# The recurrent block of an eight-core encoder trunk: two gelu buffers per chunk, the recurrence written in place, and another order on ScalarE

**Trace summary.** One profiled execution on the slowest core, in us unless ns is written; L12 is line 12 of the kernel. 1 busy time (PEld: TensorE's weight loads), 2 busy tenths in 40 slices (PEclk: granted clock), 3 DMA queues, 4 the chain that ended last, 5 costly groups with the idle time before them and its releaser, 6 DMA issues.

```text
span 2661.3 us, 36762 instructions; the slowest of 8 cores (2639.7 to 2661.3 us)
## 1 busy us (share of the span) xinstructions
PE 2174.3 (82%) x13140; PEld 1145.5 (43%) x13366; DVE 1252.1 (47%) x1740; ACT 1085.0 (41%) x2156; POOL 408.9 (15%) x378
## 2 busy tenths in 40 slices
PE   2678677777477777998999999877739989999998
PEld 1334355555245653444444444422314444444444
DVE  5456565555254444874123213466757862133112
ACT  3434344444234444763114213466637751133111
POOL 1023133332510000000110110133420001100100
PEclk9799787788689998999999999888869999999999
DMA  9013353432250003004861460311050009832531
GB/s 204 10 17 36 43 93 66 79 58 56 17 159 1 1 1 111 1 1 63 114 95 15 62 77 14 41 20 20 1 141 2 1 9 127 119 64 59 74 44 62
DMA packets 190132, 144.90 MB, mean 54 GB/s; under 512 B 33716, under 2 KB 168758, under 8 KB 188930
## 3 DMA queue, kind: packets, MB, share of 16 engines
q0 software_dynamic: 165616, 90.47, 26.6%
q1 hardware_dynamic: 24338, 52.08, 5.7%
HBM read 216.06 MB, written 16.92 MB: 88 GB/s over the span
## 4 chain that ended last, share of the span: by engine, by line
PE 66%; DVE 14%; ACT 9%; issue 7%; DMA 2%; POOL 2%; DVEq 0%; SPq 0%; ACTq 0%; POOLq 0%
PE ps L96 63%; PE ps L100 3%; DVE lxc L130 2%; DVE fxc L130 2%; ACT lA L111 1%; ACT ohx L114 1%; DVE amx L141 1%; ACT junk L111 1%; DVE lhs L147 1%; DMA g<-norm_gains 1%; DMA fws<-e_w_in 1%; DVE aob L125 1%; ACT L111 1%; DVE otmp L130 0%; DVE dYb L121 0%
## 5 line engine op out<-in xcount | busy, mean ns | idle before, releaser
L121 DVE TENSOR_TENSOR actT<-fhb,ps 128x512 bf16<-128x512 f32 x176 | 121.1, 688 | 472.9 <-PE ps L96 464.4
L96 PE MATMUL ps<-fhT,wu 128*128 128x512 bf16 x1382 | 330.3, 379 | 1.4
L96 PE MATMUL ps<-fhT,wg 128*128 128x512 bf16 x1378 | 329.7, 379 | 1.6
L96 PE MATMUL ps<-fwout,actT 128*128 128x512 bf16 x1377 | 305.5, 379 | 5.8 <-DVE actT L121 4.2
L111 ACT ACTIVATE fhb<-ps 128x512 f32<-128x512 f32 x176 | 105.1, 597 | 485.2 <-PE ps L96 485.2
L96 PEld LDWEIGHTS ps<-fhT,wu 128*128 128x128 bf16 x1408 | 137.8, 98 | 166.1
L96 PEld LDWEIGHTS ps<-fhT,wg 128*128 128x128 bf16 x1408 | 137.7, 98 | 165.6
L96 PEld LDWEIGHTS ps<-fwout,actT 128*128 128x128 bf16 x1408 | 136.5, 98 | 166.4 <-issue 6.1
L111 ACT ACTIVATE junk<-ps 128x1024 bf16<-128x1024 f32 x96 | 98.7, 1028 | 236.1 <-PE ps L96 236.1
L157 POOL DMA_DIRECT2D wg<-ffn_w_in x44 | 40.2, 914 | 897.9 <-PE ps L96 627.2
L96 PE MATMUL ps<-owout,mixT 128*128 128x512 bf16 x503 | 124.1, 400 | 41.2 <-DVE mixT L121 23.8
(11 more groups left out here) (314 smaller groups left out, 3841.9 us busy)
## 6 DMA issues: line engine op xcount, KB each, us to landing
wg<-ffn_w_in POOLq DMA_DIRECT2D x44, 512.0 KB, 8.1
wu<-ffn_w_in POOLq DMA_DIRECT2D x44, 512.0 KB, 10.6
x_sb<-x SPq DMA_DIRECT2D x16, 1024.0 KB, 22.1
fwout<-ffn_w_out POOLq DMA_DIRECT2D x22, 512.0 KB, 12.8
y<-x_sb SPq DMA_DIRECT2D x16, 512.0 KB, 2.6
fws<-e_w_in POOLq DMA_DIRECT2D x16, 256.0 KB, 4.0
fwk<-xa_wkv POOLq DMA_DIRECT2D x8, 512.0 KB, 6.7
fwv<-xa_wkv POOLq DMA_DIRECT2D x8, 512.0 KB, 8.4
```

The source lines that it names most:

```text
L96: ins = self.h.matmul(out, a, b, start=(start and i == 0), stop=(stop and i == n - 1))
L121: return self.h.tensor_tensor(out=out, in0=in0, in1=in1, op=op)
```

**Timings so far.**

| of the kernel before | |
|---|---|
| time of the profiled execution | 2662.4 us |
| span of that execution, slowest core | 2661.3 us |
| spans of the eight cores | 2639.7 to 2661.3 us |
| granted TensorE clock, mean of each core | 0.915 to 0.922 |
| TensorE (PE) busy over the span | 2174.3 us, 82% |
| VectorE (DVE) busy | 1252.1 us, 47% |
| ScalarE (ACT) busy | 1085.0 us, 41% |
| GpSimd (POOL) busy | 408.9 us, 15% |
| recurrent block, 1723 to 1976 us: span | 253.0 us |
| PE, DVE, ACT, POOL busy in it | 166.2, 167.4, 152.9, 90.5 us |

**Computes.**

```python
def rglru_mixer(h, w_in, conv_w, conv_b, gate_a_w, gate_a_b, gate_x_w, gate_x_b, a_param, w_out):
    xb, yb = jnp.split(h @ w_in, 2, axis=-1)
    gate = jax.nn.gelu(yb)
    xb = causal_conv(xb, conv_w) + conv_b                 # width 4
    xr = xb.reshape(b_, t_, LRU_BLOCKS, LRU_BW)           # 4 blocks of 256 channels
    r = jax.nn.sigmoid(einsum("btnd,nde->btne", xr, gate_a_w) + gate_a_b)
    i = jax.nn.sigmoid(einsum("btnd,nde->btne", xr, gate_x_w) + gate_x_b)
    log_a = -LRU_C * r * jax.nn.softplus(-a_param)
    a = jnp.exp(log_a)
    u = jnp.sqrt(-jnp.expm1(2.0 * log_a)) * (i * xb)
    hs[t] = a[t] * hs[t - 1] + u[t]                       # an associative scan over t
    return (hs * gate) @ w_out
```

**Change tried.** There are two gelu buffers for each c, used by even and odd chunks. The scan writes its result over its first input A3, and the buffer hs is gone. The gelus of chunk u + 1 are issued on ScalarE behind the square roots of chunk u and wait for the product of chunk u - 1; the first tap of a tile is issued ahead of its exponents. The exponents wait for the product of the chunk before (and for the copy of the carry), as they overwrite A3. The parameter rows move to other bytes.

```diff
--- before.py
+++ after.py
@@ -991,10 +991,10 @@
         f["gx"].append(m("gx%d" % i, [2, 256], BF16))
         f["xc"][i] = [m("lxc%d_%d" % (i, c), [1024], F32) for c in range(2)]
     f["xcb"] = m("lxcb", [2, 1024], BF16)
-    for n in ("A1", "A2", "A3", "hs"):
+    for n in ("A1", "A2", "A3"):
         f[n] = [m("l%s_%d" % (n, c), [1024], F32) for c in range(2)]
-    f["G1"] = [m("lG1_%d" % c, [1024], BF16) for c in range(2)]
-    f["prow"] = k.tile("prow_l", [8, 1024], F32, (m.top - 4096 - 8192) // 64 * 64)
+    f["G1"] = [[m("lG1_%d_%d" % (i, c), [1024], BF16) for c in range(2)] for i in range(2)]
+    f["prow"] = k.tile("prow_l", [8, 1024], F32, (m.top - 8192) // 64 * 64)
     f["pcol"] = k.pers[:, 0:64].rearrange("p (c r) -> p c r", r=8)
     f["c1"] = k.pers[:, 64:72]
     f["c2"] = k.pers[:, 72:80]
@@ -1131,9 +1131,9 @@
 
     def gelu(u, c):
         act.wait_ge("lY", u, c)
-        if u >= 1:
-            act.wait_ge("lm", u - 1, c)
-        act.act(f["G1"][c][:, :], k.bank(4 + 2 * c, 2), AF.Gelu_apprx_tanh).then_inc(k.up("lG", u, c))
+        if u >= 2:
+            act.wait_ge("lm", u - 2, c)
+        act.act(f["G1"][u % 2][c][:, :], k.bank(4 + 2 * c, 2), AF.Gelu_apprx_tanh).then_inc(k.up("lG", u, c))
 
     def tanh(u, q):
         ec = q // 2
@@ -1150,7 +1150,9 @@
         A1, A3 = f["A1"][c][:, :], f["A3"][c][:, :]
         act.wait_ge("ltan", u, 2 * c)
         if u >= 1:
-            act.wait_ge("lscan", u - 1, c)
+            act.wait_ge("lm", u - 1, c)
+            if u % 2 == 1:
+                act.wait_ge("lcar", u - 1, c)
         act.act(A3, A1, AF.Exp, bias=c1[:, ch:ch + 1], scale=c1[:, ch:ch + 1]).then_inc(k.up("la1", u, c))
         act.wait_ge("la1", u, c)
         act.act(A1, A1, AF.Exp, bias=c2[:, ch:ch + 1], scale=c2[:, ch:ch + 1]).then_inc(k.up("la2", u, c))
@@ -1163,19 +1165,22 @@
     act.wait_ge("lcs", 2)
     for c in range(2):
         tap(0, c)
+    for c in range(2):
+        gelu(0, c)
     for u in range(8):
-        for c in range(2):
-            gelu(u, c)
         for q in range(4):
             tanh(u, q)
         if u == 0:
             act.wait_ge("lcs", 1)
         for c in range(2):
-            exps(u, c)
             if u + 1 < 8:
                 tap(u + 1, c)
+            exps(u, c)
         for c in range(2):
             root(u, c)
+        if u + 1 < 8:
+            for c in range(2):
+                gelu(u + 1, c)
 
 def lru_dve(k, f, prev):
     dve = k.dve
@@ -1222,20 +1227,19 @@
     def scan(u, c):
         n, hf = u // 2, u % 2
         ch = 2 * n + c
-        hs = f["hs"][c]
+        hs = f["A3"][c]
         dve.wait_ge("lu2", u, c)
         dve.wait_ge("la1", u, c)
         if hf == 1:
             dve.wait_ge("lcar", u - 1, c)
-        if u >= 1:
-            dve.wait_ge("lm", u - 1, c)
-        dve.scan(hs[:, :], f["A3"][c][:, :], f["A2"][c][:, :], 0.0 if hf == 0 else carry[:, ch:ch + 1]).then_inc(
+        dve.scan(hs[:, :], hs[:, :], f["A2"][c][:, :], 0.0 if hf == 0 else carry[:, ch:ch + 1]).then_inc(
             k.up("lscan", u, c))
         dve.wait_ge("lscan", u, c)
         if hf == 0:
             dve.copy(carry[:, ch:ch + 1], hs[:, 1023:1024]).then_inc(k.up("lcar", u, c))
         dve.wait_ge("lG", u, c)
-        dve.tt(mT[:, ch, hf * 1024:(hf + 1) * 1024], hs[:, :], f["G1"][c][:, :], ALU.mult).then_inc(k.up("lm", u, c))
+        dve.tt(mT[:, ch, hf * 1024:(hf + 1) * 1024], hs[:, :], f["G1"][u % 2][c][:, :], ALU.mult).then_inc(
+            k.up("lm", u, c))
 
     for c in range(2):
         conv(0, c)
```

**Effect.** New time over old: 0.9852, so faster.

The changed kernel takes 2622.59 us (median of four runs, 2619.43 to 2627.82), the kernel before 2663.38 us (four runs, 2657.63 to 2665.49). The ratio is 0.9852, with a 95% interval of 0.983 to 0.9875: a gain of 40.8 us, of 33 to 45 us by the interval. Executions in which the cores of one die ran at a lower granted clock are left out of every time and ratio, here and in the experiments.

The account below looks back on a forecast made before the run. No engine is full in the recurrent block; a chain of 29.8 us per chunk falls to 25.2, saving 4.6 us in seven intervals (32 us) and about 2 us in the last chunk: 2663 - 34 = 2629 us, range 2618 to 2643.

Parts of the forecast that it names:

- a chain through scan, product, gelu, gates, tanh, exponents and convolution: In the recurrent block before the change: no engine is full, and this cycle of waits sets 29.8 us per chunk.
- The new ring: Cycle expected to close last in the changed recurrent block, through TensorE, ScalarE and GpSimd: 24.4 to 27.8 us, likeliest 25.2.
- The gates' term: Four gates on TensorE per chunk: 4 x 1.86 = 7.4 us, perhaps 5.6 if they run uninterrupted.
- the likeliest sum: Likeliest total of the changed block's chain of waits per chunk: 25.2 us, for 29.8 before.
- The casts' term: Two casts on GpSimd per chunk, of up to 1.9 us each: 2.2 to 3.8 us together.
- The in-place scan removes no work: VectorE's scan written over its input saves no work; the exponents' added wait on the product should end before they are reached.
- The strongest way to end slower: VectorE's in-place scan at half pace: 16 scans of 2.28 us more, 36 us, about 2665 us; chance of slower 0.02.
- a part of the ring: First tap on ScalarE, counted at 1.3 us per chunk, waiting for the projection with the exponents behind it.
- Savings: Recurrent block: 4.6 us in each of seven intervals, 32 us, about 2 us in the last chunk; all reaches the end.
- the further 2 us: Last chunk of the recurrent block: about 2 us more saved, as its exponents also start earlier.

**Why the prediction was right.**

The forecast was 2629 us, and 2622.59 was measured. The main cause of the gain is that the gelu no longer waits for the product of the chunk just before it. With that wait alone put back the kernel took 1.0006 times the time of before and its recurrent block 251.0 us, against 246.0 before and 210.3 with the whole change; with the tap in its old place and this wait dropped the block took 209.0 us. So dropping the wait is worth 37 us (245.9 to 209.0) with the tap behind the exponents, and 41 us (251.0 to 210.3) with it ahead.

- **Nothing was full, a chain through scan, product, gelu, gates, tanh, exponents and convolution set 29.8 us per chunk.** It held: the busy times of VectorE, ScalarE and GpSimd in the block are the same within 3 us, and the block became 35.7 us shorter. ScalarE had idled 7.8 to 9.4 us in front of each gelu's table load; now it does not idle there.
- **The new ring: gates, half a projection, tap, exponents, two subtractions and two casts on GpSimd, 24.4 to 27.8 us, likeliest 25.2.** It held in kind and in size. Six periods of the changed kernel, from the gelu table load of the second chunk to that of the eighth, take 1901.94 - 1752.76 = 149.2 us, 24.9 each. The chain of waits runs through these steps, and one more pass of GpSimd of 3.6 us per chunk lengthened the block by 23.1 us for eight.
- **The gates' term, 5.6 to 7.4 us.** The low bound, which the likeliest sum had used, was the right one: from the first gate to the projection six chunks take 4.8 to 6.2 us, mean 5.6. In the old kernel the last gates stood behind gaps and took 1.86 us; run in one piece, the last one took 1.03 to 1.25.
- **The casts' term, 2.2 to 3.8 us.** The likeliest sum took 3.0; the pairs took 2.0 us in three chunks and 3.3 to 3.4 in three others, mean 2.7. This is the term that put the likeliest sum 0.3 us high. The forecast had the span of the two values, but not that they would take turns.
- **The in-place scan removes no work and the exponents' new wait costs nothing.** With the scan in place alone the kernel took 1.0002 times the time of before, and the scans 2.280 us as before. The strongest way to end slower, a scan at half its pace, did not occur. The order of ScalarE around the gelu did not change either: also before, a chunk's gelus were issued next behind the roots of the chunk before it, and only the wait in front of them is new.
- **The tap ahead of the exponents was counted only as a part of the ring.** It is no gain: with the wait dropped it costs 1.3 us (209.0 to 210.3), with the wait kept 5 us (245.9 to 251.0), since the exponents, and GpSimd behind them, then wait for the projection too. With the wait kept, the tap's new place starts the convolution of a chunk 1.3 us earlier and the subtractions 3.7 us later. With the wait dropped and the tap in its old place another ring sets the pace, over VectorE's convolution and scans and the last tanh, of 24.6 us a chunk, only 0.3 below the ring through GpSimd. The forecast did not name it.
- **Savings: 32 us in seven intervals and 2 us in the last chunk, all of it at the end.** The block gave 35.7 us against the 34 that were forecast, but the parts missed and offset each other, which is luck. On the slowest core the first six intervals from scan to scan gave 5.0 us each and not 4.6 (29.84 to 24.86). The last gave 4.5, so the further 2 us did not come. The first chunk, held to gain nothing, gave 1.2: its first scan started 33.5 us behind the first tap for 34.7 before, and with the tap in its old place it was 34.6 again, so this is the earlier tap, whose convolution VectorE does ahead of that scan. The gain reached the end: the stretch behind the block is as long as before (691.5 and 691.3 us), and the total fell by 40.8 us, 33 to 45 by its interval. The other 5 us are not explained, and the forecast does not hold them.

**What to carry to other kernels.**

Look for the buffer whose reader closes a ring through several engines: the gelu tiles, freed by products that come last in the chunk, held ScalarE for 8 to 9 us per chunk, though no engine was busy for more than 71% of it. When such a wait goes, compute the next rings from the rows, as the gain ends at the longest of them; here the limit moved from 29.8 to 24.9 us, with a second ring at 24.6 and VectorE alone needing 21.2. Ask of every part of a change whether it gives time or gives room, and try each alone: here the in-place scan gave only room for the second buffer, and the reordered tap, which looked like part of the gain, cost a little.

**What the runs showed of the hardware.**

Where a cast on GpSimd and a product or scan on VectorE overlap, one of them or both take longer. The changed kernel, VectorE and then GpSimd, in a chunk where the casts meet a tensor_tensor and the scan, with the two casts apart in the last row (in ns):

```profile
1803.12 1.29 DVE L121 TENSOR_TENSOR lA<-lA,lA 128x1024 f32<-128x1024 f32 x1 [0.68 <-ACT lA L111]
1804.33 3.12 DVE L147 TENSOR_TENSOR_SCAN lA<-lA,lA 128x1024 f32<-128x1024 f32 x1
...
1808.76 2.28 DVE L147 TENSOR_TENSOR_SCAN lA<-lA,lA 128x1024 f32<-128x1024 f32 x1
```
```profile
1801.93 3.38 POOL L1040 CAST lxcb<-lxc 128x1024 bf16<-128x1024 f32 x2
...
1826.70 2.02 POOL L1040 CAST lxcb<-lxc 128x1024 bf16<-128x1024 f32 x2
...
L1040 POOL CAST lxcb<-lxc x2: 1404/1716/2028, 1801.9 to 1803.3; 128x1024 bf16<-128x1024 f32 x2
```

The scan beside the cast takes 3.12 us and the next 2.28; the two casts take 3.38 us there and 2.02 in the next chunk. The second cast starts at 1803.3 and takes 2.03 us; it looks like one that stood until the end of the tensor_tensor at 1804.4 and then ran for about its usual 1.04 us. The scan, with its start at 1804.33, looks like one that stood until the cast's end, 1.0 us later, and is 0.84 us longer. The section "SBUF: two separate sides" of SBUF — State Buffer, in the Trainium skill, says that an operation of VectorE with two SBUF inputs and a GpSimd operation that reads SBUF exclude each other for the whole instruction; these durations agree with that. With one more pass on GpSimd in each chunk the casts ended before the scan began (1810.8 and 1811.8 in one chunk); there the pairs took 2.02 us and all scans of this form 2.28 to 2.29; no run here tests the exclusion by itself.

The subtraction with a minimum on GpSimd took 3.62 us for 128x1024 f32, three and a half times the cast's 1.04. Two of them are 7.3 us of a 24.9 us ring.
